# Building the gate matrix in quarter pieces, three of them placed among the dense matrix products of a retrieval layer

## The chip, the cores and the metric

The kernel runs on one core of one Trainium2 chip. The metric is the device time of one launch in microseconds (us), from the first to the last instruction with a small fixed part around it. Lower is better.

## The reference, cut to what matters

The layer is a token-mixing part (projections, spatial gating, retention) and then a product-key retrieval part. Only the second part is touched. For each of 512 tokens and 8 heads, 16 experts are picked out of 16384 (an expert is a pair of keys, a first key and a second key, each 0 to 127), with a softmax gate for each, and then:

```python
def block(args):
    xt, it, gt = args
    act = jax.nn.gelu(jnp.einsum('td,ted->te', xt, u_tab[it]), approximate=False)
    return jnp.einsum('te,ted->td', gt * act, v_tab[it])
```

After that come a residual and a layer norm.

## The kernel before, in words

The 512 tokens are treated in two ways at the same time.

**Gathered tokens** (256 of them, two tiles of 128). For each of the 256 (tile, head, choice) triples, GpSimd gathers 128 rows of 4 KB of `peer_u` and later of `peer_v` (0.52 MB each) into two rings of six slots. VectorE has a loop over steps n = 0 to 287: in step n it multiplies gathered row n of u into a dot product (`product_row`, L1004) and adds gathered row n-32 of v to the sum (`add_row`, L1025). All other VectorE work of this phase is written into this loop at fixed step numbers: the choice of the next unit's 16 experts (`choose_gathered`, at n = 16k+2), the weights of a unit (`weights`, at n = 16k), a layer norm after step 160, and the parts of the dense path below. VectorE runs strictly in this written order.

**Dense tokens** (the other 256, `DENSE`). All 16384 experts are computed for them by matrix products, in two rounds r = 0, 1 of 64 first keys (`HALF`). SyncE streams blocks of u and v, two first keys (1.05 MB) at a time, through four slots (`dring`). In a round:

- TensorE computes 32 "act" blocks (`act`, L1173; two first keys each) into a PSUM bank, which ScalarE takes through Gelu.
- The gate of each (token, expert) has to be laid out as a dense matrix. VectorE writes one-hot matrices for the second key (`ohj`, tile name wr) and, times the gate in two float16 pieces, for the first key (`ohi`); TensorE multiplies the two per token (`gate`, L1386). A group is 8 tokens x 64 first keys, so a group is 16 products of 64 columns, and there are 32 groups in a round.
- In round 0 the Gelu is computed first and lies in `X`; VectorE multiplies the gates from PSUM into it (`dense_weights`, L1074). In round 1 ScalarE copies the gates into `X` first (L659), and VectorE multiplies each act block's Gelu into it (`gated_gelu`, L1084), at the steps that `products_after` gives.
- TensorE then adds up 64 "expert" blocks (`expert`, L1226), `X` times v.

The order of TensorE and ScalarE is the list that `static_jobs` writes: 32 act blocks, 32 gate groups, 64 expert blocks, 32 gate groups, 32 act blocks, 64 expert blocks. The PSUM banks 4 to 7 are handed out in turn to act and gate jobs, so TensorE can be at most four such jobs ahead of their readers. VectorE makes the one-hots of round 0 before step 80 and of round 1 before step 140 (`ROUND_ROW`), each round in one piece, in which no gathered row is used.

Of the kernel before, what the change touches and what calls it, by code (L numbers as in the profile page):

```python
# [22 lines left out]
GROUPS = DENSE // 8  # L23
# [41 lines left out]
def static_jobs():  # L65
# [93 lines left out]
    during = {(0, 2): 0, (0, 9): 1, (0, 20): 2, (0, 28): 3, (1, 6): 8, (1, 15): 9, (1, 23): 10, (1, 31): 11}  # L159
# [12 lines left out]
    def gate_round(r):  # L172
        for n in range(GROUPS):
            add("gate", r, n, by="dve" if r == 0 else "act")

    def dense_second_half(r, units):
        for u in units:
            jobs.append(("gelu", (u,), None))
        for n in range(HALF):
            jobs.append(("expert", (r, n), None))  # L180

    dense_first_half(0)
    gate_round(0)
    dense_second_half(0, range(4, 8))
    gate_round(1)
# [31 lines left out]
def layer(nc, x, w_in, sgu_ln_w, sgu_ln_b, sgu_w_s, sgu_b, decay_fwd, decay_bwd, gn_w, w_out, ln1_w, ln1_b,  # L217
# [10 lines left out]
    BANK = {(kind,) + arg: (b, n) for kind, arg, _, b, n in JOBS}  # L228

    ctx = ExitStack()  # L230
    with ctx:
# [76 lines left out]
        ohj = wr[:, :].bitcast(f16).rearrange("p (b q n t) -> p b q n t", b=2, q=2, t=4)  # L308
        lookd = wr[:, :].bitcast(bf16)
# [4 lines left out]
        lookg = work[:, 0:256].bitcast(bf16)  # L314
        alpha_ident = ohi[:].rearrange("p b q c n t -> p (b q c n t)")[:, 0:2 * P].bitcast(f32)
        eqi = [work[:, 256 * k:256 * k + 256].bitcast(f16).rearrange("p (q n t) -> p q n t", q=2, t=4)
# [24 lines left out]
        sel = sb("sel", [P, 2, 2, PH, TOPK])  # L341
        gated = sb("gated", [P, 2 * PH, TOPK])
# [43 lines left out]
        s_oh = sem("onehots_ready")  # L386
# [160 lines left out]
        def _(act):  # L547
# [13 lines left out]
            for kind, arg, by, b, n in JOBS:  # L561
# [82 lines left out]
                elif kind == "act" and arg[0] == 0:  # L644
                    n_ = arg[1]
                    i = FILL[2 * n_]
                    if i == 0:
                        act.wait_ge(s_chosen, 2 * PH)
                    if i == 48:
                        act.wait_ge(s_h, 2 * NT)  # L650
                    A.activation(X[:, i:i + 2, :], bank.rearrange("p (i n) -> p i n", i=2), ACT.Gelu
                                 ).then_inc(free[b], 1)
                    if n_ == HALF // 2 - 1:
                        A.drain().then_inc(s_act, 1)
                elif kind == "act":
                    A.activation(bank, bank, ACT.Gelu).then_inc(s_gl, 1)
                elif kind == "gate":
                    n_ = arg[1]
                    A.activation(X[:, :, 8 * n_:8 * n_ + 8], bank.rearrange("p (t i) -> p i t", t=8), ACT.Copy,  # L659
                                 scale=1.0 / GATE_SCALE).then_inc(free[b], 1)  # L660
                    if n_ == GROUPS - 1:
# [31 lines left out]
        def _(dve):  # L693
# [342 lines left out]
            def first_key(r, n):  # L1036

                V.tensor_tensor(eqi[n % 2], spread(0, n, HALF), both(grid[:, r * HALF:(r + 1) * HALF, :], HALF),
                                ALU.is_equal)

            def gate_rows(r, n):

                g = r * GROUPS + n
                if n + 1 < GROUPS:
                    first_key(r, n + 1)
                if r == 1 and n >= 2:
                    b, used_ = BANK["gate", r, n - 2]
                    dve.wait_ge(full[b], used_ + 1)
                V.tensor_tensor(ohj[:, g % 2], spread(1, n, NK), both(grid[:], NK), ALU.is_equal)  # L1049
                V.tensor_tensor(ohi[:, g % 2].rearrange("p q c n t -> p q c (n t)"),  # L1050
                                eqi[n % 2].rearrange("p q n t -> p q (n t)").unsqueeze(2).broadcast_to(
                                    [P, 2, PIECES, HALF * 4]),
                                pieces[:, 2 * n:2 * n + 2].rearrange("p q c t -> p (q c) t").unsqueeze(2).broadcast_to(
                                    [P, 2 * PIECES, HALF, 4]), ALU.mult)
                fence().then_inc(s_oh, 1)  # L1055
# [12 lines left out]
            def dense_weights(n):  # L1068
                b, used_ = BANK["gate", 0, n]
                dve.wait_ge(full[b], used_ + 1)  # L1070
                if n == 0:
                    dve.wait_ge(s_act, 1)
                x3 = X[:, :, 8 * n:8 * n + 8]
                V.scalar_tensor_tensor(x3, ps[:, b, :].rearrange("p (t i) -> p i t", t=8), 1.0 / GATE_SCALE, x3,  # L1074
                                       ALU.mult, ALU.mult).then_inc(free[b], 1)

            def gated_gelu(n):

                b, _ = BANK["act", 1, n]
                if n == 0:  # L1080
                    dve.wait_ge(s_gx, 1)
# [45 lines left out]
            for n in range(ROWS + LAG):  # L1127
# [9 lines left out]
                for r in range(2):  # L1137
                    if n == ROUND_ROW[0] and r == 0:
                        dve.wait_ge(s_selT, 2)
                        gate_pieces()  # L1140
                    if n == ROUND_ROW[r]:
                        first_key(r, 0)
                        fence()
                        for g in range(GROUPS):
                            gate_rows(r, g)
                            if g and r == 0:
                                dense_weights(g - 1)
                        if r == 0:
                            dense_weights(GROUPS - 1)
                            fence().then_inc(s_wgtd, 1)  # L1150
# [17 lines left out]
        def _(pe):  # L1168
# [44 lines left out]
            for kind, arg, by, b, n in JOBS:  # L1213
                if kind in ("split", "norm", "scale", "gelu", "gates"):
                    continue
                if kind == "expert":
                    r, i = arg
                    if i == 0 and r == 0:
                        pe.wait_ge(s_wgtd, 1)
# [160 lines left out]
                elif kind == "gate":  # L1380
                    r, n_ = arg
                    g = r * GROUPS + n_
                    pe.wait_ge(s_oh, g + 1)
                    for t in range(8):
                        for c in range(PIECES):
                            last = T.matmul(bank[:, t * HALF:(t + 1) * HALF], ohj[:, g % 2, t // 4, :, t % 4],  # L1386
                                            ohi[:, g % 2, t // 4, c, :, t % 4],
                                            start=(c == 0), stop=(c == PIECES - 1))
                last.then_inc(full[b], 1)
# [45 lines left out]
```

## Time and profile before

| | |
|---|---|
| median of 3 runs | 1544.34 us (1539.36 to 1544.36) |
| the profiled execution, its own time | 1541.11 us |
| its span, first to last instruction | 1539.0 us |
| TensorE matmul busy | 1342.3 us, 87% |
| VectorE busy | 1174.1 us, 76% |
| bytes moved by DMA | 444.15 MB |
| mean granted TensorE clock | 0.915 of 2.4 GHz |

All stages below are counted in us from the start of the span. The time of the profiled execution is 2.1 us above its span.

### The profile page before, as it was taken

The numbers are of one execution on the slowest core, as the hardware profiler recorded it, in microseconds if no ns is written. First come the engines' busy times: TensorE is split into PE (matmuls) and PEld (weight loads), VectorE is DVE, ScalarE is ACT, GpSimd is POOL, SyncE is SP. The second block draws the span as 40 slices with busy tenths as digits, with TensorE's granted clock in tenths as the row PEclk, the third lists the DMA queues.
The fourth block names the chain that finished last, engine by engine and source line by source line (L and its number), as shares of the span: only waits on it lengthen the run. The fifth ranks groups of instructions, "written<-read, shape, count | busy, mean of one in ns | idle before, by whom it ended". The sixth has DMA issues, their size and how long they took to land.

```text
span 1539.0 us, 17009 instructions
## 1 busy us (share of the span) xinstructions
PE 1342.3 (87%) x5906; PEld 946.1 (61%) x5906; DVE 1174.1 (76%) x2515; ACT 203.1 (13%) x320; POOL 661.3 (43%) x548
## 2 busy tenths in 40 slices
PE   8999989999999998645999996689999999999900
PEld 6787754788888876544444442578888854444400
DVE  5736436878888898599985868969898786765788
ACT  4233010211201012110000000321011010000010
POOL 2253101231434355300555555015665655666672
PEclk9999999999999998855999998579999999999955
DMA  6311523366888899800999999339999999999995
GB/s 244 125 56 54 205 69 110 108 224 236 320 339 339 323 353 393 349 24 15 336 414 413 414 413 413 122 104 343 415 402 414 413 414 414 413 414 413 412 347 216
DMA packets 118276, 444.15 MB, mean 289 GB/s; under 512 B 11568, under 2 KB 24368, under 8 KB 101808
## 3 DMA queue, kind: packets, MB, share of 16 engines
q0 software_dynamic: 73728, 268.47, 45.3%
q1 hardware_dynamic: 43888, 173.56, 28.9%
q8 instruction: 47, 0.77, 0.2%
q10 hardware_dynamic: 576, 1.05, 0.2%
q14 instruction: 37, 0.30, 0.1%
HBM read 440.93 MB, written 2.10 MB: 288 GB/s over the span
## 4 chain that ended last, share of the span: by engine, by line
PE 40%; DMA 21%; DVE 20%; POOL 7%; issue 6%; DVEq 4%; ACT 1%; SPq 0%; ACTq 0%
PE ps L1173 28%; DMA big<-in_peer_v_dram,idx 16%; PE ps L1190 6%; DMA big<-in_peer_u_dram,idx 4%; DVE y L1025 4%; POOL big L535 4%; POOL big L525 3%; DVE ohi L1050 2%; DVE big L1004 2%; DVEq L1055 2%; DVE pool_mem L1074 1%; DVE wr L1049 1%; PE ps L1332 1%; PE ps L1359 1%; PE ps L1313 1%
## 5 line engine op out<-in xcount | busy, mean ns | idle before, releaser
L525 POOL DMA_INDIRECT big<-in_peer_u_dram,idx x256 | 298.4, 1165 | 604.1 <-DVE dots L1004 475.8
L1004 DVE CUSTOM_DVE_ANT_0 big<-big,xh 128x1024 f32<-128x1024 f32 x256 | 311.7, 1224 | 79.3 <-DMA big<-in_peer_u_dram,idx 44.6
L1025 DVE SCALAR_TENSOR_TENSOR y<-big,wgt,y 128x1024 f32<-128x1024 f32 x256 | 328.3, 1282 | 54.3 <-DMA big<-in_peer_v_dram,idx 46.7
L535 POOL DMA_INDIRECT big<-in_peer_v_dram,idx x256 | 301.9, 1179 | 115.2 <-issue 71.0
L1173 PE MATMUL ps<-xT,big 128*128 128x256 f32 x1024 | 229.6, 384 | 11.7 <-issue 11.7
L1173 PEld LDWEIGHTS ps<-xT,big 128*128 128x128 f32 x1024 | 197.5, 193 | 41.7 <-issue 14.6
L1226 PE MATMUL ps<-big,pool_mem 128*128 128x512 f32 x512 | 222.3, 592 | 0.0
L1226 PEld LDWEIGHTS ps<-big,pool_mem 128*128 128x128 f32 x512 | 97.3, 190 | 122.5 <-issue 122.5
L1386 PE MATMUL ps<-ohi,wr 128*128 128x64 f16 x1024 | 73.6, 241 | 72.2 <-DVEq L1055 72.2
L1386 PEld LDWEIGHTS ps<-ohi,wr 128*128 128x128 f16 x1024 | 64.7, 124 | 81.8 <-issue 81.7
L1226 PE MATMUL ps<-y,pool_mem 128*128 128x512 f32 x256 | 114.0, 599 | 0.8 <-DVEq L1150 0.8
L1173 PE MATMUL ps<-xT,y 128*128 128x256 f32 x512 | 114.1, 381 | 0.0
L1173 PE MATMUL ps<-xT 128*128 128x256 f32 x512 | 113.1, 379 | 0.0
L1226 PE MATMUL ps<-xT,pool_mem 128*128 128x512 f32 x256 | 112.5, 592 | 0.0
L1173 PEld LDWEIGHTS ps<-xT,y 128*128 128x128 f32 x512 | 97.8, 191 | 13.4
L1173 PEld LDWEIGHTS ps<-xT 128*128 128x128 f32 x512 | 97.3, 190 | 13.2
L1173 PE MATMUL ps<-xT,pool_mem 128*128 128x256 f32 (+1 forms) x512 | 101.5, 357 | 1.8 <-ACTq L623 1.5
L1173 PEld LDWEIGHTS ps<-xT,pool_mem 128*128 128x128 f32 x512 | 87.3, 193 | 12.0 <-issue 2.4
L1226 PEld LDWEIGHTS ps<-y,pool_mem 128*128 128x128 f32 x256 | 49.1, 192 | 62.2 <-issue 61.1
L1226 PEld LDWEIGHTS ps<-xT,pool_mem 128*128 128x128 f32 x256 | 48.6, 190 | 61.2 <-issue 61.2
L403 POOL TENSOR_TENSOR weight_parts<-big,weight_parts 128x1024 fp32r<-128x1024 f32 x20 | 49.1, 2475 | 82.7 <-ACT weight_parts L551 82.6
L1190 PE MATMUL ps<-weight_parts,x_hi 128*128 128x512 f32 x320 | 81.4, 397 | 1.8 <-ACT weight_parts L551 1.8
(214 smaller groups left out, 1252.1 us busy)
## 6 DMA issues: line engine op xcount, KB each, us to landing
big<-u_pairs_dram SPq DMA_DIRECT2D x32, 1024.0 KB
big<-v_pairs_dram SPq DMA_DIRECT2D x32, 1024.0 KB
y<-u_pairs_dram SPq DMA_DIRECT2D x16, 1024.0 KB
xT<-u_pairs_dram SPq DMA_DIRECT2D x16, 1024.0 KB
y<-v_pairs_dram SPq DMA_DIRECT2D x16, 1024.0 KB
xT<-v_pairs_dram SPq DMA_DIRECT2D x16, 1024.0 KB
big<-in_w_in_dram SPq DMA_DIRECT2D x24, 512.0 KB, 5.9
pool_mem<-in_peer_w_q_dram SPq DMA_DIRECT2D x12, 1024.0 KB, 7.9
```

Of the source, the lines that this page charges most:

```text
L403: return engine.tensor_tensor(w_lo(g)[:, ks, :], w_full(g)[:, ks, :], w_hi(g)[:, ks, :].bitcast(f32), ALU.subtract)
L525: nc.gpsimd.indirect_dma_start(urow[n % RING], None, peer_u2, bass.IndirectOffsetOnAxis(ap=idx[:, u, e:e + 1], axis=0)).then_inc(s_u[n % R ...
L535: nc.gpsimd.indirect_dma_start(vrow[n % RING], None, peer_v2, bass.IndirectOffsetOnAxis(ap=idx[:, u, e:e + 1], axis=0)).then_inc(s_v[n % R ...
L1004: V.tensor_tensor_reduce(out=urow[n % RING], in0=urow[n % RING], in1=xh[:, u // PH * D:(u // PH + 1) * D], scale=1.0, scalar=0.0, op0=ALU. ...
L1025: V.scalar_tensor_tensor(acc_rows[t], vrow[n % RING], wgt[:, u % 2, e:e + 1], acc_rows[t], ALU.mult, ALU.add).then_inc(s_vadd, 1)
L1049: V.tensor_tensor(ohj[:, g % 2], spread(1, n, NK), both(grid[:], NK), ALU.is_equal)
L1050: V.tensor_tensor(ohi[:, g % 2].rearrange("p q c n t -> p q c (n t)"), eqi[n % 2].rearrange("p q n t -> p q (n t)").unsqueeze(2).broadcast_to(
L1055: fence().then_inc(s_oh, 1)
L1173: last = T.matmul(dst, lhs(i), rhs(i), start=(i == 0), stop=(i == n - 1))
L1190: last = T.matmul(dst, *((a, b_) if x_left else (b_, a)), start=(n == 0 and k == 0), stop=(n == 2 and k == KC - 1))
L1226: last = T.matmul(acc[a][:, half * 512:(half + 1) * 512], X[:, i, a * P:(a + 1) * P], rows_v[:, half * 512:(half + 1) * 512], start=False, ...
L1386: last = T.matmul(bank[:, t * HALF:(t + 1) * HALF], ohj[:, g % 2, t // 4, :, t % 4], ohi[:, g % 2, t // 4, c, :, t % 4], start=(c == 0), s ...
```

## The change

A gate group becomes a "team" of 16 tokens x 32 first keys (`QUARTER`): 32 products of 32 columns. There are now four sets (r, s) of 16 teams, r the round and s the half of its 64 first keys. Set (0, 0) stays in one piece before step 80. The other three are spread: VectorE makes one team at about every second step (`team_rows`), and TensorE has them in its list between expert blocks, or before act blocks:

- (0, 1) between the expert blocks 0 to 31 of round 0, VectorE steps 81 to 109;
- (1, 0) before the expert blocks 33, 35, ... 63 of round 0, VectorE steps 111 to 139;
- (1, 1) each team directly before the act block of the same number 0 to 15 of round 1, VectorE steps 141 to 169.

`products_after` moves by one step: act block k of round 1 is multiplied in step 142 + 15k//8 instead of 141 + 15k//8. The second key's one-hots get a third buffer (the tile `sel`). Expert blocks 0 and 32 of round 0 wait for their half of the weights.

```diff
-ROUND_ROW = (80, 140)
+ROUND_ROW = 80
+QUARTER = HALF // 2
+TEAMS = DENSE // 16
+SPREAD = ((0, 1), (1, 0), (1, 1))
+def team_rows(r, s):
+    first = {(0, 1): ROUND_ROW + 1, (1, 0): ROUND_ROW + 31, (1, 1): ROUND_ROW + 61}[r, s]
+    return [first + m * 15 // 8 for m in range(TEAMS)]
+def teams_after(n):
+    return [(r, s, m) for r, s in SPREAD for m, row in enumerate(team_rows(r, s)) if row == n]
 def products_after(n):
-    return [k for k in range(HALF // 2) if n == ROUND_ROW[1] + 1 + k * 15 // 8]
+    return [k for k in range(HALF // 2) if n == ROUND_ROW + 62 + k * 15 // 8]
...
     def dense_first_half(r):
         for n in range(HALF // 2):
+            if r == 1 and n < TEAMS:
+                add("team", 1, 1, n, by="act")
             add("act", r, n, by="act" if r == 0 else "dve")
...
         for n in range(HALF):
+            if r == 0 and n < QUARTER:
+                for m in range(TEAMS):
+                    if n == 1 + m * 7 // 4:
+                        add("team", 0, 1, m, by="dve")
+            if r == 0 and n >= QUARTER + 1 and (n - QUARTER) % 2:
+                m = (n - QUARTER) // 2
+                add("team", 1, 0, m, by="act")
             jobs.append(("expert", (r, n), None))
...
+            def team_rows_of(r, s, m):
+                g = TEAM0[r, s] + m
+                keys = grid[:, r * HALF + s * QUARTER:r * HALF + (s + 1) * QUARTER, :]
+                V.tensor_tensor(eq16, selT[:, 0, 16 * m:16 * m + 16].rearrange("p (q t) -> p q t", q=4).unsqueeze(
+                    2).broadcast_to([P, 4, QUARTER, 4]), keys.unsqueeze(1).broadcast_to([P, 4, QUARTER, 4]),
+                    ALU.is_equal)
+                fence()
+                if g >= 2:
+                    b, used_ = BANK[TEAM[g - 2]]
                     dve.wait_ge(full[b], used_ + 1)
...
+                for side in range(2):
...
+                    V.tensor_tensor(ohj3[e % 3], spread(1, 2 * m + side, NK), both(grid[:], NK), ALU.is_equal)
+                    fence().then_inc(s_oh, 1)
...
+                for r, s, m in teams_after(n):
+                    team_rows_of(r, s, m)
+                    if r == 0 and m:
+                        dense_weights(1, m - 1)
...
                 for k in products_after(n):
                     gated_gelu(k)
                 if n < ROWS:
                     product_row(n)
...
+                    for t in range(16):
+                        e = 2 * g + t // 8
+                        if t % 8 == 0:
+                            pe.wait_ge(s_oh, e + 1)
```

On TensorE, from the last expert blocks of round 0 to the first act blocks of round 1 (L1226 and L1266 expert, L1386 gate, L1428 team, L1173 and L1213 act), the order was this:

```order
L1226 MATMUL ps<-xT,pool_mem 128x512 x8
L1386 MATMUL ps<-ohi,wr 128x64 x512
L1173 MATMUL ps<-xT,y 128x256 x16
L1173 MATMUL ps<-xT,big 128x256 x32
L1173 MATMUL ps<-xT 128x256 x16
```

and is now this:

```order
L1266 MATMUL ps<-xT,pool_mem 128x512 x4
L1428 MATMUL ps<-ohi,wr 128x32 x32
L1213 MATMUL ps<-xT,y 128x256 x16
L1428 MATMUL ps<-ohi,sel 128x32 x16
L1428 MATMUL ps<-ohi,wr 128x32 x16
L1213 MATMUL ps<-xT,big 128x256 x16
L1428 MATMUL ps<-ohi,wr 128x32 x16
L1428 MATMUL ps<-ohi,sel 128x32 x16
L1213 MATMUL ps<-xT,big 128x256 x16
```

Where all 512 gate products stood ahead of the first act block (16 products), 32 team products now stand ahead of each of the first 16 act blocks.

On VectorE, from step 140 on (L1004 and L1037 product of a gathered row, L1025 and L1058 its addition, L1084 and L1122 `gated_gelu`), the order was this, just behind the last one-hots of round 1:

```order
L1050 TENSOR_TENSOR ohi<-work,pieces 128x1024
L1004 ISA big,dots<-big,xh 128x1024
L1004 ISA dots 128x1
L1025 SCALAR_TENSOR_TENSOR y<-big,wgt,y 128x1024
L1084 TENSOR_TENSOR pool_mem<-ps,pool_mem 128x512
L1004 ISA big,dots<-big,xh 128x1024
L1004 ISA dots 128x1
L1025 SCALAR_TENSOR_TENSOR y<-big,wgt,y 128x1024
L1084 TENSOR_TENSOR pool_mem<-ps,pool_mem 128x512
```

and is now, in steps 142 to 144 (L1073, L1080 and L1092 are a team's one-hots):

```order
L1092 TENSOR_TENSOR wr<-selT,grid 128x1024
L1122 TENSOR_TENSOR pool_mem<-ps,pool_mem 128x512
L1037 ISA big,dots<-big,xh 128x1024
L1037 ISA dots 128x1
L1058 SCALAR_TENSOR_TENSOR y<-big,wgt,y 128x1024
L1122 TENSOR_TENSOR pool_mem<-ps,pool_mem 128x512
L1037 ISA big,dots<-big,xh 128x1024
L1037 ISA dots 128x1
L1058 SCALAR_TENSOR_TENSOR y<-big,wgt,y 128x1024
L1073 TENSOR_TENSOR work<-selT,grid 128x512
L1080 TENSOR_TENSOR ohi<-work,pieces 128x1024
L1092 TENSOR_TENSOR wr<-selT,grid 128x1024
```

The first two L1122 are the multiplications of act blocks 0 and 1; the one-hots of team 2 stand behind the second of them and one step's product and addition.

## Rows read from the trace of the kernel before

**Rows 1.** The page: busy tenths and GB/s in 40 slices of 38.5 us.
```profile
PE   8999989999999998645999996689999999999900
...
GB/s 244 125 56 54 205 69 110 108 224 236 320 339 339 323 353 393 349 24 15 336 414 413 414 413 413 122 104 343 415 402 414 413 414 414 413 414 413 412 347 216
```

The columns of the next group: stretch, its length, then busy us and (number of instructions) of TensorE matmul, TensorE weight load, VectorE, ScalarE and GpSimd, then the granted TensorE clock (1.00 is 2.4 GHz, 0.50 is 1.2 GHz), the busy share of the DMA engines and GB/s.

**Rows 2.** Busy time in six stretches: gates 0, experts 0, gates 1, then the rest.
```profile
652.00:725.30 73.30, 36.78 (x513) 32.26 (x511) 67.84 (x121) 6.75 (x10) 0.00 (x0) 0.53 0.04 15
725.30:946.60 221.30, 221.27 (x512) 97.78 (x512) 170.94 (x322) 6.58 (x11) 126.00 (x110) 0.99 0.98 392
946.60:1019.90 73.30, 36.86 (x513) 32.30 (x513) 64.47 (x112) 18.53 (x31) 12.70 (x11) 0.52 0.37 150
1019.90:1146.60 126.70, 126.70 (x587) 111.41 (x585) 104.71 (x202) 17.44 (x29) 69.29 (x59) 0.99 0.93 359
1146.60:1461.80 315.20, 315.20 (x955) 181.00 (x953) 237.39 (x381) 27.02 (x43) 197.27 (x163) 1.00 1.02 413
1461.80:1539.00 77.20, 0.02 (x1) 0.00 (x0) 66.92 (x91) 8.04 (x15) 40.87 (x32) 0.52 0.77 281
```

The timelines have: start, us from the first start to the last end, engine, line, operation, output and inputs, number, and in brackets the idle time before it and what ended it.

**Rows 3.** Timeline of TensorE at the gate rounds and behind them.
```profile
652.03 2.16 PE L1386 MATMUL ps<-ohi,wr 128*128 128x64 f16 x32
...
725.33 8.56 PE L1226 MATMUL ps<-y,pool_mem 128*128 128x512 f32 x16 [0.83 <-DVEq L1150]
...
965.08 1.15 PE L1386 MATMUL ps<-ohi,wr 128*128 128x64 f16 x16 [18.32 <-DVEq L1055]
...
1019.91 8.07 PE L1173 MATMUL ps<-xT,y 128*128 128x256 f32 x32
1027.82 13.98 PE L1173 MATMUL ps<-xT,big 128*128 128x256 f32 x64
```

**Rows 4.** Timeline of VectorE, one group of gates in round 0.
```profile
655.59 0.69 DVE L1074 SCALAR_TENSOR_TENSOR pool_mem<-ps,pool_mem 128x512 f32<-128x512 f32 x1
656.20 0.41 DVE L1038 TENSOR_TENSOR work<-selT,grid 128x512 f16<-128x512 f16 x1
656.53 0.69 DVE L1049 TENSOR_TENSOR wr<-selT,grid 128x1024 f16<-128x1024 f16 x1
657.13 0.68 DVE L1050 TENSOR_TENSOR ohi<-work,pieces 128x1024 f16<-128x1024 f16 x1
657.93 0.69 DVE L1074 SCALAR_TENSOR_TENSOR pool_mem<-ps,pool_mem 128x512 f32<-128x512 f32 x1
```

**Rows 5.** Timeline of VectorE, two products one step apart.
```profile
957.31 1.23 DVE L1004 CUSTOM_DVE_ANT_0 big<-big,xh 128x1024 f32<-128x1024 f32 x1
...
959.88 1.23 DVE L1004 CUSTOM_DVE_ANT_0 big<-big,xh 128x1024 f32<-128x1024 f32 x1
```

**Rows 6.** Timeline of VectorE, the first act block of round 1 multiplied.
```profile
1028.70 0.69 DVE L1084 TENSOR_TENSOR pool_mem<-ps,pool_mem 128x512 f32<-128x512 f32 x1 [7.34 <-ACT ps L656]
1029.31 1.22 DVE L1004 CUSTOM_DVE_ANT_0 big<-big,xh 128x1024 f32<-128x1024 f32 x1
```

**Rows 7.** Timeline of VectorE, a unit chosen, and a layer norm (first and next instruction).
```profile
731.08 0.29 DVE L884 MAX8 top<-pool_mem 128x8 f32<-128x128 f32 x1
...
740.73 1.22 DVE L1004 CUSTOM_DVE_ANT_0 big<-big,xh 128x1024 f32<-128x1024 f32 x1
...
1103.93 1.29 DVE L730 BATCH_NORM_STATS2 st<-y 128x6 f32<-128x512 f32 x2
...
1111.09 0.69 DVE L1084 TENSOR_TENSOR pool_mem<-ps,pool_mem 128x512 f32<-128x512 f32 x1
```

**Rows 8.** Busy time while TensorE waits for VectorE ahead of gates 1.
```profile
950.80:965.00 14.20, 0.00 (x0) 0.00 (x0) 10.88 (x16) 0.00 (x0) 9.92 (x9) 0.50 1.02 411
```

**Rows 9.** Timeline of TensorE behind idle time in the projections.
```profile
280.24 15.74 PE L1173 MATMUL ps<-xT,pool_mem 128*128 128x256 f32 x64 [1.54 <-ACTq L623]
```

**Rows 10.** Timeline of VectorE, act block 15 of round 1, and the product of step 170.
```profile
1143.43 0.69 DVE L1084 TENSOR_TENSOR pool_mem<-ps,pool_mem 128x512 f32<-128x512 f32 x1
...
1146.59 1.23 DVE L1004 CUSTOM_DVE_ANT_0 big<-big,xh 128x1024 f32<-128x1024 f32 x1
```

**Rows 11.** Timeline of TensorE, one of seven such rows from 575 to 588 us.
```profile
577.19 0.59 PE L1173 MATMUL ps<-xT,big 128*128 128x256 f32 x1 [1.51 <-issue]
```

More of the change, by code:

```diff
@@ L170, in dense_first_half, with gate_round @@
                 add("selT", 1, by="act")
-    def gate_round(r):
-        for n in range(GROUPS):
-            add("gate", r, n, by="dve" if r == 0 else "act")
+    def gate_round():
+        for m in range(TEAMS):
+            add("team", 0, 0, m, by="dve")
     def dense_second_half(r, units):
@@ L179, in dense_second_half @@
         for n in range(HALF):
+            if r == 0 and n < QUARTER:
+                for m in range(TEAMS):
+                    if n == 1 + m * 7 // 4:
[3 more added lines that the diff above has]
+                add("team", 1, 0, m, by="act")
+                if m in between:
+                    jobs.append(("gelu", (between[m],), None))
             jobs.append(("expert", (r, n), None))
+    between = {1: 6, 9: 7}
     dense_first_half(0)
-    gate_round(0)
-    dense_second_half(0, range(4, 8))
-    gate_round(1)
+    gate_round()
+    dense_second_half(0, range(4, 6))
     dense_first_half(1)
@@ L228, in layer @@
     BANK = {(kind,) + arg: (b, n) for kind, arg, _, b, n in JOBS}
+    TEAM = [("team",) + rs + (m,) for rs in ((0, 0),) + SPREAD for m in range(TEAMS)]
+    TEAM0 = {rs: k * TEAMS for k, rs in enumerate(((0, 0),) + SPREAD)}
     ctx = ExitStack()
@@ L656, in _ @@
                     A.activation(bank, bank, ACT.Gelu).then_inc(s_gl, 1)
-                elif kind == "gate":
-                    n_ = arg[1]
-                    A.activation(X[:, :, 8 * n_:8 * n_ + 8], bank.rearrange("p (t i) -> p i t", t=8), ACT.Copy,
+                elif kind == "team":
+                    _, s, m = arg
+                    if m == 0:
+                        act.wait_ge(s_vblkd, QUARTER * (s + 1))
+                    A.activation(X[:, QUARTER * s:QUARTER * (s + 1), 16 * m:16 * m + 16],
+                                 bank.rearrange("p (t i) -> p i t", t=16), ACT.Copy,
                                  scale=1.0 / GATE_SCALE).then_inc(free[b], 1)
-                    if n_ == GROUPS - 1:
+                    if m == TEAMS - 1:
                         A.drain().then_inc(s_gx, 1)
@@ L1136, in _ @@
                     dense_gates()
[L1137 to L1150, printed above, removed]
+                if n == ROUND_ROW:
+                    dve.wait_ge(s_selT, 2)
+                    gate_pieces()
+                    for m in range(TEAMS):
+                        team_rows_of(0, 0, m)
+                        if m:
+                            dense_weights(0, m - 1)
+                    dense_weights(0, TEAMS - 1)
+                    fence().then_inc(s_wgtd, 1)
+                for r, s, m in teams_after(n):
+                    team_rows_of(r, s, m)
+                    if r == 0 and m:
+                        dense_weights(1, m - 1)
+                if n == team_rows(0, 1)[-1] + 1:
+                    dense_weights(1, TEAMS - 1)
+                    fence().then_inc(s_wgtd, 1)
                 for k in products_after(n):
@@ L1217, in _ @@
                     r, i = arg
-                    if i == 0 and r == 0:
-                        pe.wait_ge(s_wgtd, 1)
+                    if i % QUARTER == 0 and r == 0:
+                        pe.wait_ge(s_wgtd, i // QUARTER + 1)
                     if i % 2 == 0 and r == 1:
@@ L1379, in _ @@
                                        ident[:])
[L1380 to L1384, printed above, removed]
+                elif kind == "team":
+                    r, s, m = arg
+                    g = TEAM0[r, s] + m
+                    for t in range(16):
+                        e = 2 * g + t // 8
+                        if t % 8 == 0:
+                            pe.wait_ge(s_oh, e + 1)
                         for c in range(PIECES):
-                            last = T.matmul(bank[:, t * HALF:(t + 1) * HALF], ohj[:, g % 2, t // 4, :, t % 4],
-                                            ohi[:, g % 2, t // 4, c, :, t % 4],
+                            last = T.matmul(bank[:, t * QUARTER:(t + 1) * QUARTER], ohj3[e % 3][:, t // 4 % 2, :, t % 4],
+                                            ohi16[:, g % 2, t // 4, c, :, t % 4],
                                             start=(c == 0), stop=(c == PIECES - 1))
+                        if t == 7:
+                            last.then_inc(s_ohd, 1)
                 last.then_inc(full[b], 1)
```

52 lines of the change are left out of this document (26 added, 26 removed).

## The prediction

> **What bounds the kernel now.** I read the slices of the page first. Up to slice 16 nothing that the change touches is at work. Then there are two holes: in slices 17 and 18, and again in 25 and 26, TensorE falls to 4 to 6 tenths and the DMA rate from 413 to 15 or 104 GB/s [rows 1]. The stretches give their size [rows 2]. Gates 0 take 73.3 us with TensorE busy for 36.8 and the DMA share at 0.04. Gates 1 take another 73.3 us, of which 18.3 are a plain wait for VectorE [rows 3]. Between and behind them TensorE is busy without a gap (221.3 of 221.3, 315.2 of 315.2 us) and DMA is full at 392 to 413 GB/s. So two things set the end. Up to 1019.9 it is TensorE with VectorE's one-hots. From there to 1461.8 it is DMA, which serves the gathered rows with what the dense blocks leave. After that come 77.2 us in which only gathered rows are added, at 281 GB/s. A hole costs because no gathered row is used in it, so the ring stands full and DMA rests.
>
> **What is removed.** Set (0, 0) alone stands by itself. VectorE's costs come from one group [rows 4], start to start: first-key comparison 0.33 us (656.20 to 656.53), second-key one-hots 0.60, first-key one-hots 0.80 with the drain behind them (0.20 more than without), weights 0.61. A team has a drained comparison 0.53, first-key one-hots 0.60 and two drained second-key parts of 0.80: 2.73 us, and 3.34 with the weights. The elements of each instruction are as before (512 and 1024). Gates 0 took 73.3 us for 32 x 2.34 = 75 us of VectorE, since a little was made ahead. So 16 x 3.34 = 53.4 us become about 51, and the first expert block starts at 703 instead of 725.3: 22 us won. The 512 products of gates 1 leave TensorE's list as one piece, with the 18.3 us wait.
>
> **What is added on TensorE.** 32 narrow products took 2.16 us at 2.4 GHz [rows 3], and 16 took 1.15 at 1.2 GHz, so 16 more cost about 1.0, or 63 ns each, at either clock. A duration that doesn't follow the clock is not the columns' time. No row shows 32 columns. The lower bound is half (1.0 us per team, half the columns), the upper is the same 63 ns; I take the upper, so a team costs 2.0 us and the 48 spread teams 96 us. The Trainium skill, "TensorE: Matmul & The Clock Gate", section "Back-to-back issue gap", says that up to 64 columns a matmul costs a floor, about 25 ns, or about 62 ns where the sequencer decodes it. By that rule the trace agrees with the second figure, and a team of half as many columns per product saves nothing; by the first figure, a team would be 0.8 us.
>
> **Sets (0, 1) and (1, 0).** One step of VectorE with its rows landed is 2.57 us [rows 5]; a choice is 9.65 (731.08 to 740.73) and falls in every 16th step [rows 7]; the weights of a unit are about 0.6, an estimate from their two small instructions. In (0, 1) a team is 1.875 steps and 3.34 = 8.2 us for VectorE, against 1.75 blocks of 3.43 (221.3/64, less the slow start) and 2.0 = 8.0 for TensorE. With the choices of steps 82 and 98, VectorE is last. From 703.1 to the first half of team 15: 29 x 2.57 + 49.5 (15 teams, 14 with weights) + 19.3 + 1.1 + 2.0 = 146.4, so 849.5. TensorE then has the team and expert blocks 27 to 31: 2.0 + 17.2, so 868.7. In (1, 0) TensorE has 32 x 3.43 + 16 x 2.0 = 141.8 us and VectorE less (1.875 x 2.57 + 2.73 = 7.6 against 8.9 per team), so TensorE is last: 1010.5. DMA isn't: 1.875 x 1.05 + 1.75 x 0.52 MB in 8.2 us is 353 GB/s, below the 413 of [rows 2]. The first act block of round 1 thus starts at about 1011, 9 us earlier than the 1019.9 of [rows 3]. That the work is spread wins only this, because VectorE has 63 us more of it (194 against 75 + 32 x 1.74) and TensorE 62.
>
> **Set (1, 1): a closed loop.** Here is the step that I expect to decide. TensorE has team m directly ahead of act block m. VectorE makes team m in step 141 + 15m//8 and multiplies act block m in the step behind it, and for that it waits for the block. In the order behind the change this reads: multiply block 1, one step's product and addition, and only then the one-hots of team 2. So TensorE, when it has ended block m, waits while block m goes through ScalarE to VectorE (1027.82 to 1028.70, 0.88 us), is multiplied (0.61) [rows 3, 6], the step's rows are used (2.57), and the first half of the next team is made (0.53 + 0.60 + 0.80 and 0.05 for the semaphore = 1.98). That is 6.0 us idle. Then come 2.0 for the team and 6.9 for the block. Before, VectorE owed this loop nothing: four banks let TensorE run ahead.
>
> The idle time also costs clock. While TensorE waited ahead of gates 1 its clock was at 0.50 from 950.8 on [rows 8]. Dense work behind such a wait starts slow: 8.56 us for 7.0, 8.07 for 7.0 [rows 3], 15.74 for 13.8 [rows 9]. That is 1.1 to 1.9 lost; I take 1.5 per turn. The same page of the Trainium skill, section "HAM oscillation", tells of a loop whose wait throttles the array anew in each turn. That speaks against this change, and by it the loss would come in all turns; the sum has it in all turns from the rows alone.
>
> A turn is 6.0 + 2.0 + 6.9 + 1.5 = 16.4 us. Teams 1 and 9 come one step behind their forerunner, are made before its block is multiplied, and so cost no wait. With block 0 that leaves 13 turns: 13 x 16.4 + 3 x 8.9 = 240. The choice of step 146 stands in the idle part (9.65), so does the layer norm behind step 160 (7.2, 1103.93 to 1111.09 [rows 7]) with a unit's weights (0.6), and the choice of step 162 by the 1.8 us that it outlasts the block. Together 259, so block 15 ends at 1270, against 1131 before (1019.9 + 16 x 6.94): 139 us lost.
>
> **From there to the end.** Block 15 is multiplied in step 170, whose product then starts at 1271.5. Before, that product was at 1146.59 [rows 10] and the end 392.4 us later, with 315.2 x 0.413 + 77.2 x 0.281 = 152 MB moved [rows 2]. Now the rings stand full at that point, but two more dense pairs are ahead. 204 gathers less 12 that have landed are 100.7 MB, 48 dense pairs less about 3.5 are 46.7 MB: 147.4, or 4.5 MB less, 11 us at 413 GB/s. 1271.5 + 381.5 = 1653 for the span. TensorE itself needs 16 x 6.9 + 220 and would be done at 1600, earlier than the rows. With the 2.1 us around the span 1655, beside 1541.11 of the same execution. The median of before is 3 us above that execution and the runs spread over 5, so I say 1656.
>
> **The rivals.**
> 1. *The loop does not bind* (the side of no change). If TensorE found each team's one-hots ready when it ends a block, set (1, 1) would cost 142 us of TensorE or 152 of VectorE (28 x 2.57 + 16 x 3.34 + 27 for two choices and the norm), step 170 would come at about 1157, and the end at 1157 + 381.5 + 2 = 1541: no change. It decides if VectorE gets from block m to team m+1 in less than no time, so only if VectorE is a block ahead of the waits that I read. The order of instructions speaks against it; for it speaks only that the four banks are still there. If also narrow products cost half, (1, 0) ends 16 us earlier: 1525. Together 10 in 100, of which 4 lie below the bound of no change.
> 2. *Slow clock for whole blocks.* If in each turn all of the block runs at 1.2 GHz, a turn costs 5.4 more, 13 of them 70: 1726. For it: 8 of 16.4 us have no dense work. Against it: in [rows 3] the dense work regained the clock within its first block. 8 in 100.
> 3. *TensorE waits for its own instructions.* From 575 to 588 us, in a slice with 393 GB/s [rows 1], single products waited 1.5 us each for nothing the profile shows [rows 11], some 11 us in all. TensorE has 1024 more products, and two such events give 1678, with turns that are longer as well up to 1705. 10 in 100.
>
> The loop as worked out has the rest, 72 in 100.
>
> **How the numbers follow.** 1656 is the loop's. From below: no clock loss in the turns takes 20, narrow products at 1.5 us another 15; so 1622. From above: clock losses of 1.9 add 5, rival 3 adds up to 49; so 1710. What is left out is rival 1 with 10 and rival 2 with 8 in 100. Half a percent, 8 us, is about what a measurement of this kernel tells from no change: faster 4, within 6, slower 90 in 100.
>
> **What would show it.** Behind the change, the first expert block at 703 and the first act block at about 1011; between the first 16 act blocks, TensorE idle for about 6 us in 13 places, ended by the one-hots; VectorE waiting for ScalarE's Gelu in these steps; the DMA rate near 180 GB/s from 1011 to 1270 and 413 behind it; the clock falling again and again in that stretch. If TensorE is busy without gaps there, the forecast is wrong and rival 1 holds.

## The result

The changed kernel takes 1662.5 us (median of 8 runs, 1660.4 to 1664.5), the kernel before 1542.5 us in the same comparison: ratio 1.078, 95% interval 1.076 to 1.079. The forecast was 1656, in a range of 1622 to 1710. The profiled execution took 1657.9 us with a span of 1655.8.

The page of the changed kernel, slices of 41.4 us, against [rows 1]:

```profile
PE   8999989999999886479799988466468999999930
...
GB/s 230 113 102 1 203 51 128 215 179 329 346 341 326 356 392 285 2 223 369 266 339 264 392 312 354 147 199 204 157 203 265 376 414 413 414 414 413 413 361 222
```

One of the two deep holes is left (2 GB/s in slice 16). In place of the other there is a long shallow one: the six slices 25 to 30 have 4 to 8 tenths on TensorE and 147 to 265 GB/s. The stretches of the changed kernel answer to [rows 2] (the same columns): set (0, 0) alone, expert blocks 0 to 31, expert blocks 32 to 63, the 16 act blocks that have a team ahead of them, what TensorE has left, and the end.

```profile
652.00:700.90 48.90, 21.08 (x492) 18.47 (x489) 44.06 (x73) 6.15 (x9) 0.00 (x0) 0.53 0.07 23
700.90:867.10 166.20, 141.30 (x768) 69.71 (x769) 147.25 (x261) 0.22 (x1) 75.99 (x64) 0.90 0.81 296
867.10:1008.60 141.50, 133.67 (x801) 67.90 (x800) 124.93 (x227) 15.92 (x26) 69.09 (x58) 0.96 0.87 330
1008.60:1258.60 250.00, 154.87 (x998) 129.62 (x996) 138.36 (x257) 24.65 (x41) 76.47 (x58) 0.78 0.60 197
1258.60:1588.80 330.20, 330.20 (x1025) 194.37 (x1023) 246.94 (x394) 28.78 (x46) 202.37 (x165) 1.00 1.00 401
1588.80:1655.80 67.00, 0.21 (x1) 0.00 (x0) 57.45 (x79) 8.04 (x15) 31.43 (x27) 0.54 0.73 264
```

Up to 1008.6 us the changed kernel is 11 us ahead of the one before (1019.9). Then 16 act blocks take 250 us, where 16 x 6.94 = 111 us were enough before: 139 us more. Behind them 11 us come back (397.2 us to the end instead of 408), and that makes the 117 us between the two spans. No engine is full in that stretch: TensorE is busy 155 of 250 us, VectorE 138, DMA 0.60. That is what a chain of waits looks like. Who waits for whom there (engine and line, waited for, us in all, how often, longest):

```profile
ACT pool_mem L691 <- PE ps L1428: 105.2, 16, 16.2
...
PE ps L1428 <- DVEq L1093: 94.7, 13, 15.4
DVE pool_mem L1122 <- ACT ps L686: 94.3, 14, 8.4
```

TensorE's teams wait for VectorE's one-hots (L1093) 13 times. VectorE's multiplication of an act block (L1122) waits for ScalarE's Gelu of it 14 times, for nearly the same sum. Each waits for the other. Two turns on TensorE: team 3 and act block 3, team 4 and act block 4, and the first half of team 5:

```profile
1055.02 1.44 PE L1428 MATMUL ps<-ohi,wr 128*128 128x32 f16 x32 [15.38 <-DVEq L1093]
1056.30 9.71 PE L1213 MATMUL ps<-xT 128*128 128x256 f32 x32
1071.76 0.69 PE L1428 MATMUL ps<-ohi,sel 128*128 128x32 f16 x16 [5.75 <-DVEq L1093]
1072.48 0.71 PE L1428 MATMUL ps<-ohi,wr 128*128 128x32 f16 x16
1073.04 8.19 PE L1213 MATMUL ps<-xT,y 128*128 128x256 f32 x32
1086.97 0.69 PE L1428 MATMUL ps<-ohi,wr 128*128 128x32 f16 x16 [5.75 <-DVEq L1093]
```

And VectorE in the same time, where the multiplication of block 3 answers to [rows 6]:

```profile
1066.66 0.69 DVE L1122 TENSOR_TENSOR pool_mem<-ps,pool_mem 128x512 f32<-128x512 f32 x1 [8.42 <-ACT ps L686]
1067.27 1.22 DVE L1037 CUSTOM_DVE_ANT_0 big<-big,xh 128x1024 f32<-128x1024 f32 x1
...
1068.41 1.28 DVE L1058 SCALAR_TENSOR_TENSOR y<-big,wgt,y 128x1024 f32<-128x1024 f32 x1
1069.79 0.43 DVE L1073 TENSOR_TENSOR work<-selT,grid 128x512 f16<-128x512 f16 x1
1070.29 0.69 DVE L1080 TENSOR_TENSOR ohi<-work,pieces 128x1024 f16<-128x1024 f16 x1
1070.90 0.69 DVE L1092 TENSOR_TENSOR sel<-selT,grid 128x1024 f16<-128x1024 f16 x1
...
1081.88 0.69 DVE L1122 TENSOR_TENSOR pool_mem<-ps,pool_mem 128x512 f32<-128x512 f32 x1 [6.89 <-ACT ps L686]
```

TensorE ends block 3 at 1066.01 (1056.30 + 9.71). VectorE starts on it 0.65 us later and multiplies it (0.61), uses one step's rows from 1067.27 on (2.52), begins team 4 only at 1069.79, and TensorE goes on at 1071.76, when the first half stands (1.97). These four pieces are the idle 5.75 us, which are the same to a hundredth in both turns. In the 15.38 us ahead of team 3 the 9.65 of a choice are added.

### The profile page after: what moved, and what is told of

It is laid out like the page before. It is cut to its first block, busy times and chain, and to the rows that moved or that the text cites. A ratio compares the mean times of both kernels' runs of the same rounds, so it can differ in the third digit from the quotient of the medians.

```text
span 1655.8 us, 19253 instructions
## 1 busy us (share of the span) xinstructions
PE 1389.1 (84%) x6930; PEld 971.1 (59%) x6930; DVE 1221.4 (74%) x2579; ACT 203.1 (12%) x320; POOL 670.2 (40%) x548
## 4 chain that ended last, share of the span: by engine, by line
PE 46%; DVE 24%; DMA 12%; DVEq 6%; issue 6%; POOL 4%; ACT 1%; SPq 0%; ACTq 0%
PE ps L1213 31%; DMA big<-in_peer_v_dram,idx 8%; DVE y L1058 6%; PE ps L1230 6%; DMA big<-in_peer_u_dram,idx 4%; DVE big L1037 4%; POOL big L565 3%; DVE ohi L1080 2%; PE ps L1266 2%; DVEq L1093 2%; POOL big L555 2%; DVEq L1060 2%; PE ps L1428 2%; DVE wr L1092 1%; DVE pool_mem L1112 1%
## 5 line engine op out<-in xcount | busy, mean ns | idle before, releaser
L555 POOL DMA_INDIRECT big<-in_peer_u_dram,idx x256 | 324.0, 1266 | 712.5 <-DVE dots L1037 602.0
L1058 DVE SCALAR_TENSOR_TENSOR y<-big,wgt,y 128x1024 f32<-128x1024 f32 x256 | 328.1, 1282 | 37.5 <-DMA big<-in_peer_v_dram,idx 30.6
L1037 DVE CUSTOM_DVE_ANT_0 big<-big,xh 128x1024 f32<-128x1024 f32 x256 | 311.4, 1223 | 51.8 <-DMA big<-in_peer_u_dram,idx 29.5
L565 POOL DMA_INDIRECT big<-in_peer_v_dram,idx x256 | 285.2, 1114 | 111.2 <-issue 68.8
L1213 PE MATMUL ps<-xT,big 128*128 128x256 f32 x1024 | 242.8, 398 | 11.5 <-issue 11.2
L1266 PE MATMUL ps<-big,pool_mem 128*128 128x512 f32 x512 | 230.9, 606 | 0.0
L1213 PEld LDWEIGHTS ps<-xT,big 128*128 128x128 f32 x1024 | 204.9, 201 | 44.2 <-issue 14.3
L1266 PEld LDWEIGHTS ps<-big,pool_mem 128*128 128x128 f32 x512 | 98.1, 194 | 118.6 <-issue 118.6
L1428 PE MATMUL ps<-ohi,wr 128*128 128x32 f16 x1376 | 58.2, 192 | 114.8 <-DVEq L1093 113.9
L1428 PEld LDWEIGHTS ps<-ohi,wr 128*128 128x128 f16 x1376 | 53.2, 117 | 135.6 <-issue 132.0
L1213 PE MATMUL ps<-xT 128*128 128x256 f32 x512 | 121.1, 398 | 0.0
L1266 PE MATMUL ps<-y,pool_mem 128*128 128x512 f32 x256 | 118.9, 615 | 0.8 <-DVEq L1183 0.8
L1266 PE MATMUL ps<-xT,pool_mem 128*128 128x512 f32 x256 | 118.1, 612 | 0.0
L1213 PE MATMUL ps<-xT,y 128*128 128x256 f32 x512 | 116.6, 387 | 0.0
L1213 PEld LDWEIGHTS ps<-xT 128*128 128x128 f32 x512 | 102.5, 201 | 15.2
L1213 PEld LDWEIGHTS ps<-xT,y 128*128 128x128 f32 x512 | 99.2, 195 | 13.8
L1122 DVE TENSOR_TENSOR pool_mem<-ps,pool_mem 128x512 f32<-128x512 f32 x32 | 22.1, 691 | 110.9 <-ACT ps L686 108.8
L1213 PE MATMUL ps<-xT,pool_mem 128*128 128x256 f32 (+1 forms) x512 | 99.8, 353 | 1.8 <-ACTq L653 1.5
L1213 PEld LDWEIGHTS ps<-xT,pool_mem 128*128 128x128 f32 x512 | 86.1, 191 | 11.5 <-issue 2.4
L1266 PEld LDWEIGHTS ps<-xT,pool_mem 128*128 128x128 f32 x256 | 49.6, 197 | 59.8 <-issue 59.8
L1266 PEld LDWEIGHTS ps<-y,pool_mem 128*128 128x128 f32 x256 | 49.6, 197 | 59.7 <-issue 58.7
```

What stands on the lines that cost most here:

```text
L555: nc.gpsimd.indirect_dma_start(urow[n % RING], None, peer_u2, bass.IndirectOffsetOnAxis(ap=idx[:, u, e:e + 1], axis=0)).then_inc(s_u[n % R ...
L565: nc.gpsimd.indirect_dma_start(vrow[n % RING], None, peer_v2, bass.IndirectOffsetOnAxis(ap=idx[:, u, e:e + 1], axis=0)).then_inc(s_v[n % R ...
L1037: V.tensor_tensor_reduce(out=urow[n % RING], in0=urow[n % RING], in1=xh[:, u // PH * D:(u // PH + 1) * D], scale=1.0, scalar=0.0, op0=ALU. ...
L1058: V.scalar_tensor_tensor(acc_rows[t], vrow[n % RING], wgt[:, u % 2, e:e + 1], acc_rows[t], ALU.mult, ALU.add).then_inc(s_vadd, 1)
L1213: last = T.matmul(dst, lhs(i), rhs(i), start=(i == 0), stop=(i == n - 1))
L1266: last = T.matmul(acc[a][:, half * 512:(half + 1) * 512], X[:, i, a * P:(a + 1) * P], rows_v[:, half * 512:(half + 1) * 512], start=False, ...
```

## The experiments

All changes are against the changed kernel or a run named before it. "Base 2" below is the run with teams one step earlier and blocks one step later. Ratios are to the kernel before in the same comparison.

**1. Teams of set (1, 1) one step earlier.**

```diff
-    first = {... (1, 1): ROUND_ROW + 61}[r, s]
+    first = {... (1, 1): ROUND_ROW + 60}[r, s]
```

> VectorE makes the teams of set (1, 1) one step earlier (140 to 168 instead of 141 to 169), so that team m+1 is always made before act block m is multiplied; nothing else differs. Theory (a closed loop VectorE, TensorE, ScalarE, VectorE in which team m+1 is owed to block m): the 13 waits of 5.75 us and more go, set (1, 1) shrinks from 250 us to VectorE's own 152 us (28 steps x 2.57 + 16 x 3.34 + 27), so about 98 us less, and some of the 11 us that the end lost may come back: about 1560 us, 0.94 of the changed kernel. Rival (the stretch is slow because TensorE switches between narrow and wide products, or because VectorE has too much work there): the same instructions are still there, so about 1662 us.

Measured: 1572.6 us, ratio 1.022 (1.020 to 1.024). One number in the program takes 90 us off. TensorE's waits for one-hots, from its first act block of round 1 (1009.6 us) to the end of block 15 (1173.2), fall from 94.7 us to this:

```profile
PE ps L1428 <- DVEq L1093: 29.3, 7, 17.4
DVE pool_mem L1122 <- ACT ps L686: 11.1, 6, 2.8
```

Two of the seven, of 9.6 and 17.4 us, are 27 of these 29.3. That stretch takes 164 us instead of 250, and most of its blocks take 7.15 us, as at full clock, for instance:

```profile
1016.54 0.69 PE L1428 MATMUL ps<-ohi,sel 128*128 128x32 f16 x16
1017.07 0.69 PE L1428 MATMUL ps<-ohi,wr 128*128 128x32 f16 x16
1017.60 7.15 PE L1213 MATMUL ps<-xT,big 128*128 128x256 f32 x32
```

The same products in the same order are there, so neither their number nor the changes between narrow and wide ones made the 250 us. The run is 12 us slower than I expected: 164 and not 152.

**2. The blocks also one step later (base 2).**

```diff
-    return [k for k in range(HALF // 2) if n == ROUND_ROW + 62 + k * 15 // 8]
+    return [k for k in range(HALF // 2) if n == ROUND_ROW + 63 + k * 15 // 8]
```

> As the run before, and the multiplication of each act block of round 1 also one step later, so that TensorE may be further ahead of VectorE. If one step of distance was all that closed the loop, this adds nothing: within 5 us of the run before, about 1558 us. If the loop still half closes with one step (TensorE still waits some us per turn), this run is 10 us or more below that one.

Measured: 1564.6 us, ratio 1.016 (1.015 to 1.018), 8 us below the first run; I had allowed 5. One step of distance opened the loop, and a second is worth a little more: the 11.1 us in which VectorE waited for ScalarE's Gelu of a block are gone here. TensorE still waits 24.8 us in three places.

**3. Teams one step later.**

```diff
-    first = {... (1, 1): ROUND_ROW + 61}[r, s]
+    first = {... (1, 1): ROUND_ROW + 62}[r, s]
```

> The opposite dose: the teams of set (1, 1) one step later (142 to 170), in the step in which block m is multiplied. Theory of the loop: one more step's product and addition (2.57 us) stands between the multiplication of block m and team m+1 in all turns, and the two turns that were free (before teams 1 and 9) close as well: 13 x 2.6 + 2 x 10 = 54 us more, about 1715 us. Rival (amount of work, not its place): no change, 1662 us.

Measured: 1723.8 us, ratio 1.119 (1.117 to 1.122), 61 us more than the changed kernel where 54 were expected. From 1013 to 1325 us:

```profile
DVE pool_mem L1122 <- ACT ps L686: 155.6, 15, 11.1
PE ps L1428 <- DVEq L1093: 150.8, 16, 25.7
```

The 13 waits have become 15 (the 16th, 3.6 us ahead of team 0, stands outside the loop), and a plain one now lasts 8.32 us instead of 5.75, longer by just the 2.57 of the step that was put in between. Same work, three places: 1573, 1662, 1724 us. The loop is shown by its dose in both directions.

**4. Set (1, 1) in one piece.**

```diff
-    return [first + m * 15 // 8 for m in range(TEAMS)]
+    return [first + (m * 15 // 8 if (r, s) != (1, 1) else 0) for m in range(TEAMS)]
...
-            if r == 1 and n < TEAMS:
-                add("team", 1, 1, n, by="act")
+            if r == 1 and n == 0:
+                for m in range(TEAMS):
+                    add("team", 1, 1, m, by="act")
```

> Set (1, 1) in one piece ahead of act block 0 (VectorE step 141), only sets (0, 1) and (1, 0) spread. VectorE has 16 x 2.73 = 44 us with no gathered row used, TensorE's first act block starts at about 1008 + 43 = 1051 us, 31 us later than in the kernel before, with VectorE one or two steps further (4 to 8 us): theory 1542 + 31 - 6 = about 1567 us. If spreading the first two sets had won more than the 9 to 11 us at which the first act block came earlier, it would be below 1555 us.

Measured: 1573.5 us, ratio 1.021 (1.020 to 1.023), 6 us above the 1567 expected. The first act block started at 1053.2 us, against 1051 expected. So sets (0, 1) and (1, 0) together, which have no loop, don't pay for the rest: they bring TensorE to set (1, 1) about 10 us early, and set (1, 1) then costs more than that. This run can't tell the two sets apart; runs 6 and 8 can.

**5. Half of the second-key one-hots left out, on base 2.**

```diff
+                    if side == 0 or g < TEAMS:
                         V.tensor_tensor(ohj3[e % 3], spread(1, 2 * m + side, NK), ...)
```

> On top of the run with teams one step earlier and blocks one step later (1564.5 us). One of the two second-key one-hot instructions of each of the 48 spread teams is left out, so half of the tokens there get the one-hots of other tokens; everything else, TensorE's products too, is kept. Theory (with the loop open, VectorE's added one-hot work is what still costs against the kernel before): 48 x 0.8 = 38 us less work on VectorE, of which some 30 count, since in set (1, 0) TensorE is nearly as slow (7.9 against 8.7 us per team): about 1535 us. Rival (the spread stretches are bound by TensorE or DMA): within 5 us of 1564.

Measured: 1546.9 us, ratio 1.003 (1.001 to 1.004), 1.36 points or 21 us below base 2, less than the 30 expected. Half of the spread teams' tokens have the second keys of others here, so the gates are wrong and only the time counts. By stretch it reads like this, first base 2, then this run, in each the expert blocks 0 to 31, 32 to 63, and the 16 act blocks:

```profile
701.20:867.00 165.80, 141.20 (x767) 69.81 (x768) 147.28 (x261) 0.22 (x1) 76.03 (x64) 0.89 0.81 296
867.00:1008.20 141.20, 134.03 (x802) 68.17 (x801) 124.16 (x226) 15.92 (x26) 67.75 (x57) 0.96 0.87 329
1008.20:1165.70 157.50, 132.62 (x999) 116.18 (x997) 141.57 (x261) 24.54 (x41) 76.90 (x61) 0.90 0.84 307
```

```profile
703.60:860.00 156.40, 136.22 (x773) 68.18 (x773) 135.56 (x244) 0.22 (x1) 76.06 (x64) 0.92 0.85 317
860.00:993.20 133.20, 129.45 (x798) 66.45 (x796) 115.14 (x213) 15.92 (x26) 69.70 (x58) 0.99 0.89 341
993.20:1148.60 155.40, 132.79 (x997) 116.58 (x995) 129.18 (x242) 24.53 (x41) 77.34 (x61) 0.91 0.85 315
```

VectorE has 12, 9 and 12 us less to do; the first two stretches are 9 and 8 us shorter, the third only 2. So VectorE's work sets the pace among the expert blocks, but not among the act blocks. There TensorE stands idle for 22.6 us in two waits although VectorE has time left: it can be only a team ahead, and VectorE's two choices (9.65 us each) and the norm (7.2) stand in its way in one piece each. I had not seen that in base 2; run 8 tests it.

**6. Round 0 in one piece, only round 1 spread.** `gate_rows` and the 32 groups of round 0 are again as in the kernel before; sets (1, 0) and (1, 1) are as in base 2.

```diff
-SPREAD = ((0, 1), (1, 0), (1, 1))
+SPREAD = ((1, 0), (1, 1))
...
-        for m in range(TEAMS):
-            add("team", 0, 0, m, by="dve")
+        for n in range(GROUPS):
+            add("gate", 0, n, by="dve")
```

> Round 0's gates in one piece as in the kernel before (32 groups of 8 tokens x 64 first keys), only round 1's two sets (1, 0) and (1, 1) spread as teams, one step earlier and with the blocks one step later. VectorE has 2 x 53 us of teams replaced by 75 us. Stage by stage: first expert block at 725 us, expert blocks 0 to 31 without a gap (110 us), set (1, 0) about 140, set (1, 1) about 150, then as in the run before: 26 us less than 1564, so about 1538 us, no change against the kernel before. Rival (spreading round 1 loses by itself): above 1555 us.

Measured: 1542.6 us, ratio 1.000 (0.998 to 1.001), no change, as expected (about 1538). In the order of the run before, its stretches:

```profile
728.40:849.80 121.40, 119.15 (x265) 51.51 (x266) 99.24 (x181) 0.22 (x1) 70.93 (x64) 0.96 0.95 374
849.80:987.10 137.30, 129.95 (x794) 66.54 (x792) 124.52 (x227) 15.92 (x26) 68.28 (x58) 0.96 0.95 365
987.10:1142.70 155.60, 131.36 (x997) 115.23 (x995) 141.02 (x261) 24.53 (x41) 75.88 (x60) 0.91 0.84 309
```

The stages were expected at 110, 140 and 150 us. The first has a slow start and, between 779 and 798 us, waits of TensorE that nothing in the profile explains, with slow products around them: 5 us more than the same products took before. That is the kind of event that rival 3 speaks of.

**7. The moving side of the narrow products in neighbouring places, on base 2** (the gates are then those of other tokens).

```diff
-                                            ohi16[:, g % 2, t // 4, c, :, t % 4],
+                                            ohi16[:, g % 2, t // 4, c, 8 * (t % 4):8 * (t % 4) + 8, :],
```

> As the base of the run before last, but the narrow products read their 32 moving columns from neighbouring places instead of every fourth (the gates are then those of other tokens). A narrow product came every 33 ns and a 64-column one every 62 ns, at either clock. If that is the price of reading every fourth float16 value, it falls below 28 ns here; if it goes by columns or instructions alone, it stays at 33 ns. The whole time stays within 8 us of 1564, since TensorE does not set the pace of these stretches.

Measured, in a single run: 1562.8 us. Two halves of a team at full clock:

```profile
1015.90 0.67 PE L1428 MATMUL ps<-ohi,sel 128*128 128x32 f16 x16
1016.42 0.68 PE L1428 MATMUL ps<-ohi,wr 128*128 128x32 f16 x16
```

16 products in 0.52 us (start to start) against 0.53 before: 33 ns each. The price is not that of reading every fourth value.

**8. Choices and norm moved out of the spread steps, on run 6.**

```diff
+MOVED = {8: 84, 9: 92, 10: 100, 11: 108, 12: 172}
 def chosen_before(n):
...
-    if n % TOPK == 2 and n // TOPK + 2 < GUNITS:
-        units.append(n // TOPK + 2)
+    for u in range(2, GUNITS):
+        if u != 7 and n == MOVED.get(u, (u - 2) * TOPK + 2):
+            units.append(u)
...
                     gate_pieces()
+                    choose_gathered(7)
...
-                if n == PH * TOPK + LAG:
+                if n == 190:
```

> On top of the run with round 0 in one piece and only round 1's sets spread (1542.6 us). VectorE's choices of units 9 to 12 and the norm of the first tile leave the steps 111 to 170, in which it also makes teams: unit 7 is chosen at the start of the gates of round 0, while VectorE waits there for TensorE anyway, units 8 to 11 in steps 84 to 108, unit 12 in step 172, the norm in step 190. Theory (VectorE sets the pace of the two spread stretches, DMA that of the rest): set (1, 0) loses 19 us of VectorE's work and becomes TensorE's, 149 to about 130 us, set (1, 1) loses 26 and goes from 155 to about 133, the steps 80 to 110 grow by up to 10: about 30 us less, 1512 us. Rival (DMA is the bound there as well): within 5 us of 1542.

Measured: 1504.6 us (5 runs), ratio 0.976 (0.974 to 0.977): 38 us faster than the kernel before, the fastest of all, and 7 us below the 1512 expected.

```profile
728.70:850.20 121.50, 115.84 (x264) 50.97 (x264) 110.55 (x249) 0.22 (x1) 64.94 (x62) 0.98 0.96 381
850.20:978.60 128.40, 128.33 (x792) 66.32 (x793) 114.45 (x162) 15.92 (x26) 71.90 (x61) 0.98 1.00 392
978.60:1108.00 129.40, 129.07 (x997) 113.36 (x995) 116.67 (x167) 24.43 (x41) 74.02 (x59) 1.00 0.97 362
```

The third stretch goes from 155.6 to 129.4 us with the same one-hots, and TensorE is busy for all but 0.3 of them. In run 6 it waited there twice for one-hots, 8.25 us behind the choice and 15.88 behind the norm and the next choice. These 24.1 us, with the slow clock behind each, are the 26 us won: the interruptions were the cost, and not the sum of VectorE's work, of which run 5 took 12 us out of this stretch and won 2. The second goes from 137.3 to 128.4. The first is as long as before (121.4 and 121.5), but not because the choices are free there: TensorE waits 5.7 us for the first team behind them, and the 5 us of run 6's unexplained waits are absent.

**9. The same moves on base 2.** The edits are those of run 8.

> The same moves on the run with teams one step earlier and blocks one step later (three sets spread, ratio 1.0163). There the steps 81 to 110 are VectorE's as well, so the two more choices in them cost 19 us, while set (1, 0) wins 14 (TensorE then sets its pace) and set (1, 1) 24: 19 us less, about 1.004 of the kernel before.

Measured: 1550.7 us, ratio 1.005 (1.003 to 1.007), as expected (1.004).

**10. The same moves on the kernel before.**

> The same moves on the kernel before, without any spreading. Its two holes stay, and outside of them DMA sets the pace, so VectorE's relief is worth little: within 6 us of the kernel before. If this one were as fast as the run with round 1 spread, the spreading would have no part in the gain.

Measured: 1537.8 us, ratio 0.996 (0.995 to 0.998), 5.5 us faster, as expected (within 6). The moves alone win little, spreading round 1 alone wins nothing (run 6), both together win 38 us.

## Why the prediction was right

**The closed loop** was the deciding step, and it was there as put: 13 waits, 5.75 us idle in a plain turn where 6.0 was worked out, none ahead of teams 1 and 9, the choice of step 146 added in full (15.38). Block 15 was said to end at 1270 us and ended at 1258.6. Runs 1 and 3 show the cause, not only the place. The number is as close as it is because errors of 5 to 14 us cancel; they follow.

**The milestones ahead of it**: first expert block at 703 (700.9 measured), expert block 32 at 868.7 (867.1), first act block of round 1 at about 1011 (1008.6). The last one is luck. I had TensorE as the slower engine in set (1, 0), with 141.8 us at 2.0 a team, and compared VectorE per team only, without the choices of steps 114 and 130. At 1.06 a team TensorE needs 127 us. With its two choices VectorE needs 16 x 7.6 + 2 x 9.65 = 141, so VectorE was last, by nearly the same figure. The trace has three waits of TensorE for one-hots there, 7.7 us in all, with slow products behind them, and run 8, which takes both choices out, has 128.4 us for this stretch.

**The price of a narrow product** was mis-sized. I took the upper bound, 63 ns as for 64 columns; it is 33 ns, and a team costs 1.06 us, not 2.0. Behind a wait it costs 1.28, because its second half stands only 0.72 us after the first. From the first act block to the end of block 15 the teams took 18.8 us where I had 32, 13 us too much; the blocks took 5 us more than I had. Both together are most of the 9 us that this stretch was shorter than 259. The fact that the 64-column price did not follow the clock had led me to a fixed price per instruction. That does not follow: the price halves with the columns and still does not follow the clock. Of the two floors of the Trainium skill, "TensorE: Matmul & The Clock Gate", section "Back-to-back issue gap", the trace rules out about 62 ns at 32 columns; about 25 ns is below the 33 seen, so no run here shows whether there is such a floor.

**The clock** was taken at 1.5 us per turn. The 13 blocks behind a wait took 8.13 to 9.71 us, 8.89 in the mean, against 7.15 for block 1, which had none ahead: 1.7 us. The mean clock of the stretch was 0.78, and in run 8 it is 1.00. All dense blocks at half clock (rival 2) is ruled out: a block would take 14 us.

**From step 170 to the end** I gave 383 us from block 15's end; it took 397. This is the second mis-sized term, and it hides the first: 14 us too little against 11 too much. Two things are in it.

The bytes. From the product of step 170 (1260.03 us) to the end 150.1 MB were moved, 100.7 of them by the gathers, as I had counted. But I had set gathers and dense pairs alone (147.4 MB) against all that was moved before (152), which holds some 2 MB of output too. So 1.9 MB less are moved and not 4.5. The 2.6 MB between are 6 us at 413 GB/s.

The rate. It is low in the first 80 us only: 363 and 378 GB/s in the two stretches of 40 us from 1260 on, where the kernel before had 414 in both. The difference is 3.5 MB or 8 us. At this point VectorE has no block waiting, where in the kernel before TensorE was more than two blocks ahead:

```profile
1259.42 0.69 DVE L1122 TENSOR_TENSOR pool_mem<-ps,pool_mem 128x512 f32<-128x512 f32 x1 [6.83 <-ACT ps L686]
...
1266.40 0.69 DVE L1122 TENSOR_TENSOR pool_mem<-ps,pool_mem 128x512 f32<-128x512 f32 x1 [1.38 <-ACT ps L686]
...
1273.24 0.69 DVE L1122 TENSOR_TENSOR pool_mem<-ps,pool_mem 128x512 f32<-128x512 f32 x1 [3.81 <-ACT ps L686]
```

The first wait belongs to block 15's own turn; behind it VectorE waits 7.7 us in five places. That VectorE uses rows later there, and so frees their places later, would explain the rate, and other runs fit: run 1 has 10.3 us of such waits and the same 395.8 us from step 170's product to the end, and run 10, which puts a choice and the norm in that time instead, has 401.6 where the kernel before has 392.4. But no run takes these waits away alone, so the cause is not shown. The gain of 11 us that I took from the full rings shows in no run: all that have spread teams take 395 to 400 us there, the kernel before 392.4.

**Rival 1** would have had the loop open. Run 1 is that case, made on purpose, and it came to 1573, not 1541. The working of this rival took 152 us for set (1, 1) with only VectorE's sum; the interruptions by two choices and the norm were in the sum, but not that TensorE idles through them (29 us in run 1) and then has its own work still to do, so that VectorE waits in turn (11.1 us). Step 170's product came at 1174.7 us there and not at 1157, and from it to the end the same 14 us are missing. **Rival 3**, waits for instructions, did not show: among the waits of 1008.6 to 1258.6 us TensorE's products have none of that kind. Run 6 has one such event, of about 5 us.

**That spreading wins only about 10 us up to the first act block** was right. Runs 5, 6 and 9 say why: with quarter pieces the second key's one-hots are made twice per token and round, VectorE's work grows, and among the expert blocks of round 0 it sets the pace.

## What to carry to other kernels

When pieces of one engine's work are placed among another's, write down for each piece what its maker is owed before it makes the next one. If piece m+1 comes behind the use of result m in the maker's order, the engines take turns; the four banks did not help here (their number was not varied). One position earlier was worth 90 us here, and the sign is a stretch in which no engine is full and two waits of nearly the same sum point at each other. Once the loop is open, look for long single pieces in the maker's order that the reader's small lead can't cover, and move them to where another resource sets the pace.

## What the runs showed of the hardware

A float16 product of 128 rows with 32 moving columns, each with its own weight load, came every 33 ns, and with 64 columns every 62 ns. Neither followed the clock: 16 narrow products took 0.69 us at a granted clock of 1.00 (1015.62 us) and at 0.50 (1071.76), 16 wide ones 1.15 us at 0.50, and 32 of them 2.16 at 1.00. At 1.00 narrow ones took as long with the moving side read from neighbouring places (run 7). About 1 ns per column, without regard to the clock, was not what I expected; what sets it was not tried further.

The clock was lost by waits of 5.75 us and more: 0.78 in the mean of the stretch with 13 such waits, 0.91 in run 6 with two longer ones (8.25 and 15.88), 1.00 in run 8, whose only wait there is 0.2 us. Behind the first wait it stood at 0.50 (1029.6 to 1033.0 us) and was back at 1.00 by 1036.0, within the same act block.
